# Down projection of an encoder layer: the weight tails move from GpSimd to VectorE

**Profile.** The page is one execution under the profiler, slowest core; times in us unless marked ns, Lnnn a source line. Parts: engine busy times, 40 slices in busy tenths (PEclk is TensorE's granted clock), DMA queues, the critical chain, the costliest instruction groups (busy, mean ns, idle before and its releaser), DMA issues. The chain is left out here.

```text
span 2797.1 us, 33499 instructions
## 1 busy us (share of the span) xinstructions
PE 2656.8 (95%) x12528; PEld 2209.5 (79%) x12528; DVE 1550.6 (55%) x2428; ACT 849.6 (30%) x1528; POOL 714.5 (26%) x363
## 2 busy tenths in 40 slices
PE   6999999998989998999978999997999999899998
PEld 5888888887869996787766888885888888788886
DVE  5300000005547767444439999998565566575797
ACT  3311111112247761221225434434222223222233
POOL 2020011112122316223303666664000000222221
PEclk9999999999989999999989999998999999999999
DMA  4322235765676636556555777776767786986885
GB/s 144 105 83 72 66 112 162 249 203 209 208 202 178 196 113 225 171 169 183 167 170 213 277 268 282 277 275 221 229 217 224 222 247 227 312 315 212 275 276 199
DMA packets 258632, 570.34 MB, mean 204 GB/s; under 512 B 65560, under 2 KB 96920, under 8 KB 254872
## 3 DMA queue, kind: packets, MB, share of 16 engines
q1 hardware_dynamic: 237224, 547.23, 59.3%
q10 hardware_dynamic: 21248, 20.97, 2.2%
HBM read 384.60 MB, written 201.72 MB: 210 GB/s over the span
## 5 line engine op out<-in xcount | busy, mean ns | idle before, releaser
L2375 PE MATMUL ff_psum<-ff_w,ff_hid 128*128 128x512 f32 x1848 | 424.7, 392 | 10.5 <-DVE ff_y L2053 5.6
L2375 PEld LDWEIGHTS ff_psum<-ff_w,ff_hid 128*128 128x128 f32 x1848 | 349.8, 189 | 85.2 <-issue 8.6
L454 PE MATMUL in_psum<-in_hA,in_w 128*128 128x512 f32 x1440 | 327.9, 389 | 0.0
L1908 POOL TENSOR_TENSOR ff_w<-ff_wraw,ff_w 128x512 fp32r<-128x512 f32 x147 | 264.3, 1818 | 240.1 <-ACT ff_w L2179 240.0
L454 PEld LDWEIGHTS in_psum<-in_hA,in_w 128*128 128x128 f32 x1440 | 270.3, 188 | 56.1
L2328 PE MATMUL ff_psum<-ff_h,ff_w 128*128 128x512 f32 x1056 | 250.5, 397 | 26.5 <-DVE ff_h L1972 21.0
L2328 PEld LDWEIGHTS ff_psum<-ff_h,ff_w 128*128 128x128 f32 x1056 | 202.1, 192 | 71.2 <-issue 22.2
L2328 PE MATMUL ff_psum<-ff_h,ff_again 128*128 128x512 f32 x1056 | 245.8, 392 | 5.3 <-DVE ff_h L1972 4.2
L2328 PEld LDWEIGHTS ff_psum<-ff_h,ff_again 128*128 128x128 f32 x1056 | 199.5, 189 | 48.0 <-issue 4.6
L333 DVE CAST in_w<-in_raw 128x1024 fp32r<-128x1024 f32 x20 | 13.9, 693 | 394.3 <-PE in_psum L454 352.5
L1499 PE MATMUL mo_psum<-mo_act,mo_w 128*128 128x512 f32 x768 | 186.0, 399 | 23.8 <-POOL mo_w L1331 14.7
(11 more groups left out here) (196 smaller groups left out, 4022.6 us busy)
## 6 DMA issues: line engine op xcount, KB each, us to landing
split<-ff_w SPq DMA_DIRECT2D x154, 512.0 KB, 3.5
ff_again<-split SPq DMA_DIRECT2D x154, 512.0 KB, 4.3
in_raw<-hidden SPq DMA_DIRECT2D x67, 512.0 KB, 6.1
ff_wraw<-in_w_up_dram SPq DMA_DIRECT2D x44, 512.0 KB, 5.5
hidden<-mo_front SPq DMA_DIRECT2D x44, 512.0 KB, 3.2
ff_b_near<-in_w_down_dram SPq DMA_DIRECT2D x66, 256.0 KB, 6.5
ff_b_far<-in_w_down_dram SPq DMA_DIRECT2D x66, 256.0 KB, 6.2
mo_front<-hidden SPq DMA_DIRECT2D x33, 512.0 KB, 5.7
```

Of the source, the lines that this page charges most:

```text
L454: last = nc.tensor.matmul(ps[:, bank], half(a, t)[:, k], hT(c, k, b * BLK, BLK), start=(k == 0 and (a, c) == SPLIT[0]), stop=(k == KD - 1 ...
L1908: nc.gpsimd.tensor_tensor(split_out(i, 1), parts(i), f32(split_out(i, 0)), ALU.subtract).then_inc(w_tail, 1)
L2375: last = nc.tensor.matmul(ps[:, tile_bank(i)], hid[:, q % SA, a, i * P:(i + 1) * P], w[:, (MADE + q) % RING, e], start=(k == 0 and (a, e) ...
```

**Timings so far.**

- time, median of 3: 2791.77 us (2784.15 to 2794.12)
- profiled execution: 2798.93 us, span 2797.1 us
- TensorE busy, whole span: 2656.8 us (95%)
- VectorE busy: 1550.6 us (55%)
- ScalarE busy: 849.6 us (30%)
- GpSimd busy: 714.5 us (26%)
- share of L2375 (matmuls of this stage) in the chain that ended last: 12% of the span

**Computes.**

```python
up = depthwise_conv_seq(h2 @ w_up, conv_w, conv_b)
val, gate = jnp.split(up, 2, axis=-1)
x = x + (jax.nn.silu(gate) * val) @ w_down
...
return rms_norm(x, final_g)
```

**Modification.** The loop of 77 weight tails leaves GpSimd's program. VectorE gets the same operation as a function, called behind the activation tail of the same step (for step 0, which has its activation tail earlier, ahead of that of step 1).

```diff
@@ block.gpsimd
             tails(1, 4 * (PER - RING), PREP)
-            for q in range(NQ):
-                i = MADE + q
-                pool.wait_ge(w_head, i + 1)
-                nc.gpsimd.tensor_tensor(w[:, i % RING, 1], b_raw(q)[:, 0], f32(w[:, i % RING, 0]),
-                                        ALU.subtract).then_inc(w_tail, 1)
@@ block.vector
+            def weight_tail(q):
+                i = MADE + q
+                dve.wait_ge(w_head, i + 1)
+                T.tensor_tensor(w[:, i % RING, 1], b_raw(q)[:, 0], f32(w[:, i % RING, 0]), ALU.subtract).then_inc(w_tail, 1)
...
+            weight_tail(0)
             hid_tail(1)
+            weight_tail(1)
             c_one_two(LAST)
             combine_raw(2)
             sides(LAST, GATE)
             hid_tail(2)
+            weight_tail(2)
             combine_raw(3)
             sides(LAST, VAL)
             hid_tail(3)
+            weight_tail(3)
             combine_raw(4)
             product(LAST)
             mend_edge(1)
             for q in range(4, NQ):
                 if q + 1 < NQ:
                     combine_raw(q + 1)
                 hid_tail(q)
+                weight_tail(q)
                 p, k = divmod(q, KD2)
                 if q == 5:
                     mend(1)
                 if p and k == 2:
                     for i in range(TH):
                         evict(p - 1, i)
```

**Forecast.** TensorE was taken to set the end in the down projection. Boundaries of 10.9 us and some 7.4 us in the last product sum to 18.3 us more: 2810 us, range 2799 to 2821; slower 0.72.

**Outcome.** New time over old: 1.0082, so slower.

The changed kernel takes 2814.55 us, median of 4 runs (2813.29 to 2817.71); the kernel before, beside it, 2792.23 us. The ratio is 1.0082, with a 95% interval of 1.0068 to 1.0095: it is slower by 22 us.

What follows compares the result with a forecast made beforehand.

Steps and rivals of the forecast that it cites:

- The order at the boundary: Product boundaries: evictions wait behind ScalarE's head and the weight tail; TensorE stands still three times 2.7 us, once 2.1.
- The first boundary: First product boundary, already late before the change: 0.7 us more, part of 10.9 us over all boundaries.
- The last product: Last product, before its last four steps: VectorE has 48 us of work behind the boundary, making some 7.4 us more.
- The strongest way to no change: Without GpSimd beside it VectorE loses stretched operations, last product keeps pace, only boundaries remain: about 2802 us; within 0.5% 0.23.

**Why the prediction was right.**

The time rose by 22 us because VectorE makes the third step's weight tail ahead of the evictions of the product before, and that tail cannot be made until the whole product before is done. Moving only these six tails behind the evictions, with all 77 still on VectorE, took the time from 2814.55 to 2789.11 us. Adding only such a wait to the old kernel, with no work for VectorE, took it from 2792.91 to 2819.55 us. The load itself cost nothing measurable.

- *The order at the boundary, forecast as pauses of TensorE of 2.7 us and one of 2.1.* Right: 2.79 and 2.19. The head's 0.63, the tail's 0.69 and two evictions of 0.60 lie one behind the other, with semaphores between them. (The forecast let the evictions before run from 2477.6 us on, where its view cut the row off; they began at 2475.85.)
- *The first boundary, forecast 0.7 us worse.* The tail is in that chain, with 0.60 us ahead of the evictions, but the boundary did not get worse: the combination in front of it took 1.23 us instead of 1.91, beside a GpSimd that was now idle. From the landing of that combination's data to the first matmul it was 4.3 us after and 4.4 before. The sum had the cost and not the gain.
- *The last product, forecast 7.4 us longer up to its last four steps.* The mechanism, a VectorE queue that starts late and ends behind TensorE, was right, and the size was too large: the queue ended 45.6 us after the product before instead of the 48 that were forecast, and TensorE resumed about 5.3 us later than before, counted from the end of the product before. The sum had added durations as the rows print them, 1.22, 0.68 and 1.90 for a pair; in an unbroken queue the next operation starts about 0.08 earlier, and the chain shows steps of 1.14, 0.60 and 1.73. Over some thirty operations that is the 2.4 us. For a long queue, take the step from the chain.
- *The clock, not forecast.* TensorE's granted clock was 0.58 to 0.67 of full speed in the first 3.5 to 4 us behind the four pauses of 2.79 us, a mean between its two levels of 1.2 and 2.4 GHz, and 0.50, the lower level, in the first 3.7 us of the last group, the last four steps. Products 2, 4 and 5 took 61.7 us instead of 60.1, and the last 36 matmuls of the chain 11.3 instead of 10.1: 6 us in all outside the last product's queue, and the largest term that the sum lacked. It was to be had from the profile before: the kernel already had two such restarts, with a granted clock of 0.50 in the first 4.4 us behind a pause of 5.62 us, and of 0.68 behind one of 2.21. The Trainium skill tells of this in "TensorE: Matmul & The Clock Gate", section "HAM oscillation — how this bites in real kernels": a wait between stretches of matmuls can make the next stretch start at the lower rate. The trace agrees in kind, with 1.6 us per product, but behind pauses shorter than the gaps that the page names; here the measurement decides.
- *The strongest way to no change, that VectorE gets back the time by which GpSimd beside it had stretched its operations.* It did come back: the 128x512 combinations fell from a mean of 0.938 to 0.684 us between 2405 and 2775 us, and VectorE's busy time rose by only 2 us (1550.6 to 1552.6) although 77 operations of 0.687 us, 53 us of work, were added. It did not save the last product, because the evictions, which had begun more than 7 us before the product before ended, now began 1.45 us behind its end; with the evictions first, the same VectorE work left a last pause of only 1.6 us.

So the forecast of 2810 us lay 4.5 us under the measured time: 6 us of lowered clock were left out, against about 2.1 too much for the last product and 0.7 too much for the first boundary. Of the remaining 1.3 us, 0.4 is in the pauses at products 2 to 5 and 0.5 in the kernel before, which took 2792.23 us beside the changed kernel and 2791.77 when the forecast was made. That the sum came this close is in part luck: its errors had opposite signs.

**What to carry to other kernels.**

Before an operation is put into an engine's queue, ask what it waits for, and what stands behind it: an in-order queue passes every wait on to all that follows. Here a 0.69 us operation in the wrong place held up evictions that were ready, six times, and the price was 25 us against the same operations one place later. When a pause is created on TensorE, look in the profile before for what a pause like it cost behind it: here each pause of 2.79 us was followed by 1.6 to 1.7 us of slower matmuls, and those of 0.75 to 1.35 us by none.

**What the runs showed of the hardware.**

In this stage VectorE and GpSimd slowed each other. With both at work VectorE's busy time was only 2 us below that with all 77 tails on VectorE (1550.6 against 1552.6). Three rows of the kernel before, in order of time, show overlaps:

```profile
2485.41 1.37 DVE L2036 TENSOR_TENSOR ff_a_far<-ff_a_far 128x1024 f32<-128x1024 f32 x1
...
2485.86 2.07 POOL L1927 TENSOR_TENSOR ff_w<-ff_b_near,ff_w 128x512 fp32r<-128x512 f32 x1 [0.17 <-ACT ff_w L2203]
...
2486.70 1.78 DVE L2039 TENSOR_TENSOR ff_b_far<-ff_b_far 128x512 f32<-128x512 f32 x1
```

Alone the three take 1.22, 1.30 and 0.68 us. One group of VectorE, before (line, operation, count, busy us, mean ns, idle before):

```profile
L2036 DVE TENSOR_TENSOR ff_a_far<-ff_a_far 128x1024 f32<-128x1024 f32 x13 | 23.4, 1797 | 4.3 <-DMA ff_a_far<-hidden 4.3
```

and after:

```profile
L2031 DVE TENSOR_TENSOR ff_a_far<-ff_a_far 128x1024 f32<-128x1024 f32 x13 | 15.8, 1218 | 1.2 <-DMA ff_a_far<-hidden 1.2
```

The Trainium skill, "SBUF — State Buffer", section "Who interferes with whom", says that an operation of VectorE with two inputs in SBUF contends with one of GpSimd that reads SBUF, because its second input comes through a read port that GpSimd also uses, and that this port pair is locked by one engine at a time. The trace agrees: these operations have two such inputs, and in the rows GpSimd's operation ends 1.15 us after the VectorE operation before it (2487.93 against 2486.78) and VectorE's next one 0.55 us after GpSimd's (2488.48), each by a little less than its own time alone, as if they took turns.

The granted clock did not follow the length of a pause alone. Behind the four pauses of 2.79 us and one of 2.94 us it fell, behind 0.75 to 1.35 us product lengths stayed at 60.1, and behind 1.59 us, with the evictions first, it was 1.00; but behind 2.19 us it was 1.00 in the changed kernel, and behind 2.21 us, in the kernel before at 2763.3 to 2767.0 us, 0.68. What decided between these two was not tested.
